# Summing the squares of six chunks on GpSimd ahead of one matmul, in the middle stage of a transformer layer on 8 cores

## The diff under test

GpSimd adds the squares of chunks 0 to 5 in ACC (f32), the last of its five adds with a bf16 result in SQX; TensorE takes that sum and the squares of chunks 6 and 7, three matmuls per norm. ScalarE waits for GpSimd's adds (g_ss) before it writes a square buffer again. ACC and SQX are shared with the sums of squares that GpSimd forms for the tile after next in the stretch, and so these wait as well.

```diff
+        def squares_sum(i, which, c):
+            m = 2 * i + which
+            pool.wait_ge(a_ss, 8 * m + c + 1)
+            if c == 1:
+                if i and not which:
+                    pool.wait_ge(g_sq, 8 * min(i, NT - 2))
+                if m:
+                    pool.wait_ge(g_ss, 5 * m)
+                pool.tensor_tensor(ACC[:], SQM[:, 0, :], SQM[:, 1, :], op=ALU.add).then_inc(g_ss, 1)
+                return
+            pool.wait_ge(g_ss, 5 * m + c - 1)
+            pool.tensor_tensor(SQX[:, 0, :] if c == 5 else ACC[:], ACC[:], SQM[:, c % 2, :], op=ALU.add).then_inc(g_ss, 1)
+
         def middle(i):
             if main:
                 for j in range(4):
                     refill("out", i, j)
+                    for c in ((), (1,), (2, 3), (4, 5))[j]:
+                        squares_sum(i, 0, c)
...
             if main:
                 for j in range(4):
                     refill("xo", i, j)
+                    for c in ((), (1,), (2, 3), (4, 5))[j]:
+                        squares_sum(i, 1, c)
...
             if c == 0:
+                pool.wait_ge(g_ss, 10 * (a - 2) + 10)
                 pool.tensor_tensor(ACC[:], x, x, op=ALU.mult).then_inc(g_sq, 1)
...
             pool.wait_ge(pe_sx, 8 * (a - 1))
+            pool.wait_ge(pe_ss, 6 * (a - 2) + 4)
             pool.tensor_tensor(SQX[:, 0, :], ACC[:], x, op=ALU.add).then_inc(g_sq, 1)
...
         def added_squares(n, oc, bank):          # TensorE
+            if oc == 6:
+                pe.wait_ge(g_ss, 5 * (n // 8) + 5)
+                pe.matmul(PSB[bank], ONES, SQX[:, 0, :], start=True, stop=False).then_inc(pe_ss, 1)
             pe.wait_ge(a_ss, n + oc + 1)
-            pe.matmul(PSB[bank], ONES, SQM[:, oc % 2, :], start=(oc == 0), stop=(oc == 7)).then_inc(pe_ss, 1)
+            pe.matmul(PSB[bank], ONES, SQM[:, oc % 2, :], start=False, stop=(oc == 7)).then_inc(pe_ss, 1)
...
                     out_project(i, oc)
-                    if oc >= 2:
-                        added_squares(16 * i, oc - 2, 3)
...
-                    if oc >= 2:
-                        if oc == 2 and ahead:
-                            pe.wait_ge(a_v, 8 * a + 8)
-                        added_squares(16 * i + 8, oc - 2, B_O)
+                    if oc == 2 and ahead:
+                        pe.wait_ge(a_v, 8 * a + 8)
...
         def added_squares(i, n, oc):             # ScalarE
             act.wait_ge(v_xadd, n + oc + 1)
-            if n + oc >= 2:
-                act.wait_ge(pe_ss, n + oc - 1)
+            m = n // 8
+            if oc >= 2:
+                act.wait_ge(g_ss, 5 * m + (1, 1, 2, 3, 4, 5)[oc - 2])
+            elif m:
+                act.wait_ge(pe_ss, 3 * m + oc - 1)
             act.activation(SQM[:, oc % 2, :], XT[:, oc, :], AF.Square).then_inc(a_ss, 1)
```

More of the change, by code:

```diff
@@ L374, in build_program @@
         sem(n) for n in ("v_add", "v_xadd", "v_ht", "v_xqd", "v_xod", "v_empty", "v_u", "v_carry", "v_act", "v_own", "v_pwt"))
-    g_sum, g_halo, g_mul, g_sq, g_own = (
-        sem(n) for n in ("g_sum", "g_halo", "g_mul", "g_sq", "g_own"))
+    g_ss, g_sum, g_halo, g_mul, g_sq, g_own = (
+        sem(n) for n in ("g_ss", "g_sum", "g_halo", "g_mul", "g_sq", "g_own"))
     loads, first, kept = [], {}, {}
@@ L1237, in norm @@
         def norm(i, which, bank):
-            act.wait_ge(pe_ss, 16 * i + 8 * which + 8)
+            act.wait_ge(pe_ss, 6 * i + 3 * which + 3)
             act.wait_ge(v_ht, 16 * i + 8 * which)
```

## The program it belongs to

```python
def _rms_norm(x, g):
    xf = x.astype(jnp.float32)
    y = xf * lax.rsqrt(jnp.mean(xf * xf, axis=-1, keepdims=True) + EPS)
    return (y * g.astype(jnp.float32)).astype(x.dtype)

        h = _rms_norm(x, norm_mix_g[l])
        ...
        x = x + jnp.concatenate([pool, attn], axis=-1) @ w_out[l]
        h = _rms_norm(x, norm_xattn_g[l])                 # first norm of the middle stage
        m = _rms_norm(mem, norm_mem_g[l])
        x = x + _cross_attention(h, m, w_xq[l], w_xkv[l], xq_norm_g[l], xk_norm_g[l], w_xo[l])
        h = _rms_norm(x, norm_ffn_g[l])                   # second norm of the middle stage
        x = x + _conv_ffn(h, w_up[l], conv_w[l], conv_b[l], w_down[l])
```

## Baseline

| | us |
|---|---|
| time, median of 3 runs | 2322.37 |
| lowest and highest | 2282.29, 2446.58 |
| profiled execution, its own time | 2283.98 |
| span of the profiled core | 2281.3 |
| PE (TensorE) busy | 2108.5 (92%) |
| DVE (VectorE) busy | 1402.0 (61%) |
| ACT (ScalarE) busy | 1401.7 (61%) |
| POOL (GpSimd) busy | 557.3 (24%) |

### One profiled run, no edit

How to read it: one execution, slowest core, us unless ns; L and a number is a source line. 1 busy time by engine, 2 the same in 40 slices (tenths; PEclk the granted TensorE clock), 3 DMA queues, 4 the chain that set the end, 5 groups by cost and what they waited for, 6 DMA issues and landing times.

```text
span 2281.3 us, 45474 instructions; the slowest of 8 cores (2272.1 to 2281.7 us)
## 1 busy us (share of the span) xinstructions
PE 2108.5 (92%) x14006; PEld 1046.0 (46%) x14006; DVE 1402.0 (61%) x2586; ACT 1401.7 (61%) x2314; POOL 557.3 (24%) x534
## 2 busy tenths in 40 slices
PE   4789988999999999999999999999999999998899
PEld 1534443444444445454454445544455454553333
DVE  5656883768646893668727686276761667712494
ACT  4446651666626765567756677576886668882451
POOL 1300561017400470006400163001630003400041
PEclk9889989999999999999999999999999999999999
DMA  9879759478784967647675344544445623334244
GB/s 208 157 190 217 142 96 226 147 144 178 159 239 109 205 147 172 205 119 187 163 211 154 123 138 137 171 148 124 129 121 152 191 89 112 98 113 151 74 139 138
DMA packets 133718, 349.29 MB, mean 153 GB/s; under 512 B 15472, under 2 KB 22384, under 8 KB 133104
## 3 DMA queue, kind: packets, MB, share of 16 engines
q1 hardware_dynamic: 112112, 280.00, 40.4%
q0 software_dynamic: 21376, 66.40, 18.4%
HBM read 362.26 MB, written 48.76 MB: 180 GB/s over the span
## 4 chain that ended last, share of the span: by engine, by line
PE 68%; DVE 12%; issue 8%; ACT 6%; DMA 4%; SPq 0%; DVEq 0%; POOL 0%; ACTq 0%; POOLq 0%
PE dd L764 29%; PE dd L1162 10%; PE dd L1085 7%; PE dd L909 5%; PE dd L1106 4%; PE dd L961 3%; DVE SCR L1698 2%; PE dd L855 2%; DVE SCR L1742 1%; DMA WR<-kept_d 1%; ACT PT L1404 1%; DVE HT L1496 1%; PE dd L1090 1%; PE dd L928 1%; PE dd L817 1%
## 5 line engine op out<-in xcount | busy, mean ns | idle before, releaser
L764 PE MATMUL dd<-HT,WR 128*128 128x512 bf16 x3152 | 746.4, 384 | 30.1 <-DVE SCR L1701 13.7
L744 POOL TENSOR_TENSOR SCR<-SCR 128x512 f32<-128x512 f32 x176 | 268.6, 1526 | 1005.6 <-DVE SCR L1704 1002.8
L764 PEld LDWEIGHTS dd<-HT,WR 128*128 128x128 bf16 x3152 | 294.8, 98 | 381.3 <-issue 79.6
L1404 ACT ACTIVATE PT<-dd 128x1024 bf16<-128x1024 f32 (+2 forms) x387 | 365.4, 960 | 89.4 <-PE dd L1085 58.9
L1418 ACT ACTIVATE SCR<-dd,VEC 128x512 f32<-128x512 f32 x352 | 273.9, 779 | 166.6 <-PE dd L764 125.0
L1162 PE MATMUL dd<-SCR,WR 128*128 128x512 bf16 x1320 | 314.3, 380 | 6.0 <-DVE SCR L1701 2.5
L1698 DVE SCALAR_TENSOR_TENSOR SCR<-dd,VEC,SCR 128x511 f32<-128x511 f32 x352 | 262.0, 744 | 90.0 <-ACT ZZ L1419 84.4
L1701 DVE SCALAR_TENSOR_TENSOR SCR<-dd,VEC,SCR 128x510 f32<-128x510 f32 x352 | 263.3, 748 | 38.2 <-DVE SCR L1698 1.8
L1231 ACT ACTIVATE SCR<-XT 128x512 bf16<-128x512 f32 x128 | 80.7, 630 | 331.9 <-DVE XT L1503 321.7
L1085 PE MATMUL dd<-QTA,KR 80*128 80x512 bf16 x896 | 267.9, 380 | 7.7 <-ACT PT L1404 5.5
L1404 ACT ACTIVATE SCR<-dd 128x1024 bf16<-128x1024 f32 (+2 forms) x189 | 176.5, 934 | 44.1 <-PE dd L1085 31.9
(11 more groups left out here) (166 smaller groups left out, 2679.1 us busy)
## 6 DMA issues: line engine op xcount, KB each, us to landing
WR<-kept_d SPq DMA_DIRECT2D x198, 512.0 KB, 4.2
XS<-xT SPq DMA_DIRECT2D x112, 256.0 KB, 4.8
WR<-kept_d SPq DMA_DIRECT2D x81, 352.0 KB, 3.5
WR<-w_up POOLq DMA_DIRECT2D x48, 512.0 KB, 7.1
WR<-kept_d SPq DMA_DIRECT2D x72, 256.0 KB, 3.3
XT<-xT SPq DMA_DIRECT2D x64, 256.0 KB, 6.0
kept_d<-WR SPq DMA_DIRECT2D x30, 512.0 KB, 5.6
WR<-w_dn POOLq DMA_DIRECT2D x39, 352.0 KB, 6.2
```

The source lines that it names most:

```text
L744: pool.tensor_tensor(VL[m % 3], GA[m % 3], VL[m % 3], op=ALU.mult).then_inc(g_mul, 1)
L764: mm = pe.matmul(PSB[bank][:, 0:cols], wt[:, k, cc * 128:(cc + 1) * 128], src[:, k, 0:cols], start=(k == 0), stop=(k == KC - 1))
L1404: act.activation(PT3[m % 3][:, 0:end], DD[m % 2][:, 0:end], AF.Exp, scale=0.125).then_inc(a_pt, 1)
```

## Measured

The edit cost 1.2% of the run time.

The changed kernel takes 2312.48 us (median of 10 runs, lowest 2309.96) against 2284.94 us (lowest 2281.37): a ratio of 1.0125, 95% interval 1.0112 to 1.0137. It is 28 us slower. The profiled execution took 2314.69 us, its slowest core 2313.7 us. The median of 2322.37 us shown ahead was of three runs, two of them disturbed, which the ratio leaves out.

A forecast was written before the change was run, and what follows sets the result against it. The prediction took TensorE to set the pace where the change acts: 17 us saved, less 3 us hidden and 6 us for late norms, gives 8 us off 2284 us, so 2276 us, range 2260 to 2298 us.

The forecast's parts named there:

- 17 us won on TensorE: All 16 norms: 80 square-sum matmuls fewer at about 0.21 us each save 17 us of TensorE.
- One matmul more costs 0.21 us, five per norm: Output projection: two square-sum matmuls back to back take 0.59 us against 0.38 for one; the change removes five per norm.
- The adds keep up with chunks 1.73 us apart: Projections: GpSimd's adds take 1.28 us, 1.47 with bf16 result, so six chunks are summed before chunk 7 is squared.
- strongest way to slower: Adds over 1.73 us or slowing VectorE: 16 norms 3 to 4 us late, 2326 us; no chance of its own.
- Where GpSimd loads, the norm ends about 2 us late; four norms, 8 us less some overlap, 6 us: Perhaps four norms in loading tiles: adds 4 and 5 follow the last load, delaying ScalarE's last square; 6 us charged.
- In the second projection 3 us of the gain are hidden: Second projection: TensorE already idles 0.28 us for ScalarE's mask copies, so 3 us of the gain are not regained.

The follow-up runs named there:

- both edits: GpSimd's adds moved ahead of the loads that hold them up, and eight square buffers instead of two, against the changed kernel: 2286.10 us, ratio to before 0.9994.

## Review

### Why the prediction was wrong

The forecast was 2276 us, 8 us faster (17 us won on TensorE, less 3 us that are hidden and 6 us for late norms), with a range of 2260 to 2298 us; the change made the kernel 28 us slower (2312.48 us, ratio 1.0125).

**The main cause** is a ring of waits in the first three tiles. GpSimd's adds stand in its program behind weight loads that wait for TensorE (in tile 0 for a store to memory); ScalarE can't write the next square before an add has freed one of two buffers; its mask copies (the attention masks of the next tile, from PSUM to SBUF) stand behind the square; TensorE waits for the mask copies, and the next load waits for TensorE. With the adds moved ahead of the loads, and nothing else, the ratio to before falls from 1.0125 to 1.0020; with eight buffers instead of two, and nothing else, to 1.0022; with the change left out in tiles 0 to 2 alone, to 0.9992.

- **"One matmul more costs 0.21 us, five per norm": right.** The first projections of tiles 4 to 7 went from 15.06 to 13.98 us, 1.08 us for five matmuls. With GpSimd used only in nine norms, in which no add stands behind a load that waits for a store and no mask comparison runs beside it, its adds moved ahead of the loads and eight buffers, the kernel became 8.5 us faster (interval 5 to 12 us), against 9.6 us by this price.
- **"The adds keep up with chunks 1.73 us apart": right.** An add took 1.15 us. Of the forecast's strongest way to slower, adds of over 1.73 us did not come about; its other half, that they slow VectorE beside them, did, at 1.5 to 2.2 us per tile in six tiles and not at 3.5 us in each of 16 norms.
- **"Where GpSimd loads, the norm ends about 2 us late; four norms, 8 us less some overlap, 6 us": this step failed.** It saw that the loads stand between the adds, it had the number of norms right, and for the end of tile 0's second norm its mechanism was right (TensorE waited 2.08 us for the sum). But it followed the late adds only to ScalarE's last square and the matmuls that end the norm. The diff has ScalarE wait for GpSimd from the third square of every norm on, and in tiles 1 and 2 mask copies for TensorE follow in ScalarE's program. The second projections became 8.0 and 8.4 us longer, tile 0's first norm 8.5 us (a load there waited 9.2 us for a store), and tiles 0 and 1 lost 5.0 and 7.0 us more in the stretch behind: 37 us in all, where 6 were charged. In tile 1 4.6 us of the 7.0 are TensorE waiting for a mask copy; most of the rest there goes with the clock, granted at 0.66 of full speed around that wait, with eight matmuls at 3.57 us instead of 1.89.
- **"In the second projection 3 us of the gain are hidden": wrong in sign for tiles 3 to 6.** They lost 1.2 to 2.1 us each. The forecast read one wait of 0.28 us for a mask copy there; the same projection has another of 0.85 us, so TensorE was held up by the making of the masks before the change already, more than the forecast took from that row. The masks wait for VectorE's comparison, which took 1.05 to 1.1 us instead of 0.26 us when it started beside a GpSimd add. With the adds cut to 8 columns the comparisons were all at 0.19 to 0.29 us and those projections at 18.8 to 19.1 us, under the 19.3 to 19.9 of before. Eight buffers alone had helped little there (20.6 to 21.1 us against 20.8 to 22.0), so waiting for GpSimd through ScalarE was not the main cause in those tiles. The kernel before had the sign of it in its trace (core 5): an operation of VectorE on 4 columns, with both operands in SBUF, takes 0.15 us when no GpSimd operation runs, and 1.02 us when it starts within a GpSimd add, ending 0.02 us after it.

```profile
235.20 0.15 DVE L1704 TENSOR_TENSOR SCR<-SCR,ZC 128x4 f32<-128x4 f32 x1
...
264.71 1.27 POOL L706 TENSOR_TENSOR ACC<-ACC,XS 128x512 f32<-128x512 f32 x1 [0.20 <-POOL XS L702]
...
264.98 1.02 DVE L1704 TENSOR_TENSOR SCR<-SCR,ZC 128x4 f32<-128x4 f32 x1
```

- **TensorE's clock** was not in the sum. Its busy time fell by 4.3 us in the mean of the 8 cores (2099.4 to 2095.1 us) with 80 matmuls fewer, where 17 us were forecast, as it ran part of the others at 1.2 GHz after standing still; with the adds moved ahead of the loads and eight buffers it fell by 12.3 us (2087.1 us). The lower clock follows from the waits and makes them dearer: without the ring it is rarer (0.980 to 0.984 of full speed as the mean of a core with both edits, 0.973 to 0.981 in the changed kernel, 0.982 to 0.986 before).

Left open: how the 5.0 us behind tile 0's second projection divide. With the adds moved ahead of the loads they fell to 2.1 us; with eight buffers alone they stayed (5.2 us).

### What to carry to other kernels

When work moves to an idle engine, write down what stands in front of it in that engine's program, and follow its result to every engine that waits for it, those that wait only for a buffer too: each has a program of its own behind that wait, and one that leads back to the first closes a ring, in which a norm forecast to end 2 us late cost 8 us here. Place each piece behind the last wait that it needs anyway and ahead of the next, or give it buffers enough that nobody waits for it. And look at which short VectorE operations on a paced chain would run beside GpSimd's.

### What the runs showed of the hardware

- A VectorE comparison with two operands in SBUF, started within a GpSimd add of two SBUF operands, ended only behind it: of 0.26 us alone, it took 1.05 us, until 0.1 us after the add's end (1556.96 and 1557.07 us). VectorE's sums of a PSUM and an SBUF operand kept their 0.69 us beside an add. The Trainium skill, "GPSIMD Engine Reference", section "Key points", says that GpSimd shares its SBUF interfaces with VectorE and contends with VectorE instructions in a 2-port mode or with two SBUF inputs; the trace agrees, and shows the contention here as a full wait for the add's end. By that rule an operation with one SBUF input in the plain mode is spared, and the 0.69 us agree.
- GpSimd's add of a bf16 and an f32 operand was no slower than its f32 adds, 1.15 us against 1.28 us. The Trainium skill, the same page, section "Performance versus the Vector engine", has about 2.6 cycles per element at 1.2 GHz; 512 elements would take 1.1 us by it, an estimate that the 1.15 us bear out.
- TensorE's granted clock was 1.00 of full speed until it stood still for 3.7, 2.9 and 4.6 us in one projection and behind it; in the three stretches of 7 to 10 us in which these waits ended it was 0.83, 0.76 and 0.66, and eight matmuls took 3.57 us (1.2 GHz) instead of 1.89 (2.4 GHz).
